# Value stages of two expert layers: twelve seven-product couples in place of nine, and no plain tail

## The chip, the cores and the metric

The kernel runs on one core of one Trainium2 chip. The metric is the device time of one execution in microseconds (us); lower is better. Five engines work side by side, each through its own queue in order: PE (TensorE, matrix products), DVE (VectorE), ACT (ScalarE), POOL (GpSimd) and SP (SyncE, which here only issues DMAs). They wait for one another by semaphores.

## The reference, cut to what matters

A residual stream of 256 tokens by 1024 features passes a mixer, an expert layer, a second mixer, a second expert layer, a third mixer and a gated feed-forward block. The change lies in the two expert layers alone. What they compute, with 8 heads and 128 by 128 = 16384 experts:

```
s1 = einsum('bshd,hnd->bshn', q[..., 0, :], keys[:, 0]); s2 = the same with q[..., 1, :], keys[:, 1]
# the best 16 of each, then the best 16 of their 256 sums: per token 8 x 16 experts and softmax gates
act = gelu(einsum('td,ted->te', ht, u[et]))
out = einsum('te,ted->td', gt * act, v[et])
```

The kernel does not gather. It multiplies all 16384 rows of u by the tokens, scales the results by gates that are zero for the experts that a token did not choose, and multiplies by all rows of v. The rows of v come as 128 pieces of 128 experts by 1024 features, so the value product is a sum over 128 pieces of (256 tokens x 128 experts) times (128 experts x 1024 features).

## The kernel before

Every matrix product is made in three passes of a rounded format: an operand is cut into a high part (ACT copies and rounds it) and a low part (DVE subtracts the high part from the whole); PE then adds high by high, low by high and high by low. A piece of weights goes from DRAM into one of three slots of `ring` (SP), ACT makes `w_hi`, DVE makes `w_lo` (`low`, L1374), and PE uses them. The ring slot is free for SP again once DVE's low part is done; the slot of `w_hi` is free for ACT once PE has used the piece.

**The value stage.** Its first 64 pieces are all plain. While they run, the gates of the second half of the activations are still being built: PE spreads them, DVE multiplies them in (L1875). The second 64 rows, the subject here, are a fixed sequence written out by hand with the numbers `HEAD, COUPLED, BETWEEN, TAIL`. There are `DIRECT` plain pieces d = 0, 1, ... and `COUPLED` couples s = 0, 1, ...; `pair_after(d)` says which couple, if any, follows plain piece d.

- A plain piece (`direct`) is 12 products of 128 x 512 on PE (L2672 to L2674), into banks 4 to 7. For it ACT makes `w_hi` (L666) and the high part of the activations (L1024), and DVE makes `w_lo` (L1374) and the low part of the activations (`chunk`, L1381).
- A couple takes two pieces at once and makes the 2 by 2 block product with 7 block products in place of 8: 21 products of 128 x 512 on PE (L2693 to L2695) in place of 24. They go into banks 0 to 3 and also 4 to 6. Their blocks are sums: DVE makes 7 sums first (`pair_sums`, L1966 to L1976), ACT then makes four high parts (`pair_part` 0 to 3, L1019) and DVE four low parts (L1986). The weights of a couple do not use `ring`; SP loads them into one of two buffers, `pair_raw`.
- The fold: after the last couple, ACT copies bank 0 into `pair_ends` (L1053), DVE makes four sums of it with banks 1 to 3 (L2000 to L2006), and adds them to banks 4 to 7 (L2013) between the last two plain pieces. In the last plain piece PE waits, bank by bank, for these four adds.

**Behind the stage.** ACT makes the high parts of the first two pieces of what comes next (`highs(n[0] + 2)`, L666), and only then copies banks 4 to 7 into `by_token` (L811). PE turns these copies back to features by tokens (L2795), and DVE adds them to the stream (L1469). After the second expert layer the next pieces are `sb_in`. SP's queue there is: the last pieces of v, a wait for the last couple, three tables of the third mixer (512, 256 and 256 KB, which lie where `pair_raw` lay), and then the pieces of `sb_in`. After the first expert layer no table stands in between.

Of the kernel before, what the change touches and what calls it, by code (L numbers as in the profile page):

```python
# [35 lines left out]
PIECE = 1024  # L36
PARTS = 2
UP = 2.0 ** 14
HEAD, COUPLED, BETWEEN, TAIL = 5, 9, 4, 5
DIRECT = HEAD + COUPLED * BETWEEN + TAIL  # L40
CB = 512


CONV_CH, CONV_W = 512, 31
# [29 lines left out]
def build(nc, a, out):  # L74

    ctx = ExitStack()
    with ctx:
# [283 lines left out]

            return g["pair_low"], (4 * COUPLED + 4) * layer + count

        def pair_summed(layer, s, count):

            return g["pair_summed"], 7 * (COUPLED * layer + s) + count

        def unit_bank(u):
            return bank[u % UNITS]
# [46 lines left out]
        def _(sp):  # L416
# [61 lines left out]
            def stream_coupled(layer):  # L478

                k0 = starts[f"v{layer}b"]  # L480
                for d in range(DIRECT):
                    s = pair_after(d - 2)
                    if 0 <= s < COUPLED - 2:
                        sp.wait_ge(*pair_summed(layer, s, 6))
                        sp.wait_ge(*pair_low(layer, 4 * s + 1))
                        load_pair(layer, s + 2)
                    sp.wait_ge(*low_bits(k0 + d - RING))
                    load(a[f"v{layer}"][direct_row(d)], k0 + d)
# [160 lines left out]
        def _(act):  # L649
# [293 lines left out]
            def experts(layer):  # L943
# [57 lines left out]
                def pair_part(s, part):  # L1001

                    b = s % 2
                    acts = big[:, couple_row(s) * T:(couple_row(s) + 2) * T]
                    if s >= 2:
                        act.wait_ge(*pair_free(layer, s - 2, 1 if part == 0 else 2))
                    elif part < 2:
                        act.wait_ge(g["pieces_used"], starts[f"v{layer}"] + (HALF if s else (38, 46)[part]))
                    if part == 0:
                        act.wait_ge(*pair_arrived(layer, s))  # L1010
                        dst, src = pair_hi[b][0], pair_raw[b][:, 0:3 * CB]
                    elif part == 1:
                        act.wait_ge(*pair_summed(layer, s, 6))
                        dst, src = pair_hi[b][1], pair_sum[s % 3]
                    else:
                        act.wait_ge(*pair_summed(layer, s, 7))
                        dst = act_hi[b][:, (part - 2) * 4 * P:(4, 7)[part - 2] * P]
                        src = acts if part == 2 else act_sum[b]
                    A(dst, src, ACT.Copy).then_inc(g["pair_high"], 1)  # L1019
# [20 lines left out]
                for k in range(RING + BODY * loops, HALF):  # L1040
                    highs(first_v + k + 1)
                    v_chunk(k)
                act.wait_ge(g["gated"], 64 * layer + 64)
                for d in range(DIRECT):
                    direct_chunk(d)
                    for ahead, parts in ((3, (0,)), (2, (1,)), (1, (2, 3))):
                        s = pair_after(d + ahead)
                        if s >= 0:
                            for part in parts:
                                pair_part(s, part)  # L1050
                    if d == DIRECT - 3:
                        act.wait_ge(*pair_free(layer, COUPLED - 1))
                        A(pair_ends[:, 0:CB], bank[0][:, :], ACT.Copy).then_inc(g["pair_high"], 1)  # L1053
                n[0] += HALF + DIRECT
                highs(n[0] + 2)
                by_token_out()
# [284 lines left out]
        def _(dve):  # L1341
# [387 lines left out]
            def top16(vals, idx, src, groups, width, every, keep_up):  # L1729
# [15 lines left out]
                for half in range(2):  # L1745
# [5 lines left out]
                    if not half:  # L1751
# [2 lines left out]
                            counted(V.match_replace(row(j), at(vals, j, 0), row(j), NEG_BIG))  # L1754
                        settle()

            def experts(layer):
                q_out = lambda s: b3(big[:, s * 512:(s + 1) * 512], 2)
                raw_norm(1 + 2 * layer, 1, [("low", 2), ("low", 3), ("low", 4), ("root", 0), (q_out, 0), ("low", 5), ("h", 0)]
# [194 lines left out]
                def pair_sums(s):  # L1954

                    raw, out, row = pair_raw[s % 2], pair_sum[s % 3], couple_row(s) * T
                    a11, a21, a12, a22 = (big[:, row + j * P:row + (j + 1) * P] for j in range(4))
                    s2, s1, s4 = (act_sum[s % 2][:, j * P:(j + 1) * P] for j in range(3))
                    b12 = raw[:, 3 * CB:4 * CB].rearrange("p (o n) -> p o n", o=1).to_broadcast([P, 2, CB])
                    dve.wait_ge(g["gated"], 2 * (T // GROUP_T) * (layer + 1))  # L1960
                    dve.wait_ge(*pair_arrived(layer, s))
                    if s < 2:
                        dve.wait_ge(g["pieces_used"], starts[f"v{layer}"] + 32)
                    else:
                        dve.wait_ge(*pair_free(layer, s - 2))
                    V.tensor_tensor(b3(out[:, 0:2 * CB], 2), b12, b3(raw[:, CB:3 * CB], 2), ALU.subtract).then_inc(g["pair_summed"], 1)  # L1966
                    V.tensor_tensor(s1, a21, a22, ALU.add).then_inc(g["pair_summed"], 1)
                    dve.wait_ge(*pair_summed(layer, s, 1))
                    V.tensor_tensor(out[:, 2 * CB:3 * CB], raw[:, CB:2 * CB], out[:, CB:2 * CB], ALU.subtract).then_inc(g["pair_summed"], 1)
                    dve.wait_ge(*pair_summed(layer, s, 2))  # L1970
                    V.tensor_tensor(a21, a21, a11, ALU.subtract).then_inc(g["pair_summed"], 1)
                    V.tensor_tensor(s2, s1, a11, ALU.subtract).then_inc(g["pair_summed"], 1)
                    dve.wait_ge(*pair_summed(layer, s, 3))
                    V.tensor_tensor(out[:, 3 * CB:4 * CB], raw[:, 0:CB], out[:, 2 * CB:3 * CB], ALU.subtract).then_inc(g["pair_summed"], 1)
                    dve.wait_ge(*pair_summed(layer, s, 5))
                    V.tensor_tensor(s4, a12, s2, ALU.subtract).then_inc(g["pair_summed"], 1)  # L1976

                def pair_part(s, part):

                    b = s % 2  # L1980
# [8 lines left out]
                for d in range(DIRECT):  # L1989
                    direct(d)  # L1990
                    if pair_after(d + 3) >= 0:
                        pair_sums(pair_after(d + 3))
                    for ahead, parts in ((2, (0,)), (1, (1,)), (0, (2, 3))):
                        s = pair_after(d + ahead)
                        if s >= 0:
                            for part in parts:
                                pair_part(s, part)
                    if d == DIRECT - 3:
                        dve.wait_ge(*pair_high(layer, 4 * COUPLED + 1))
                        step(V.tensor_tensor(e21, bank[2][:, :], e11, ALU.add))  # L2000
                        settle()
                        step(V.tensor_tensor(e12, bank[1][:, :], e21, ALU.add))
                    if d == DIRECT - 2:
                        settle()
                        step(V.tensor_tensor(e22, bank[3][:, :], e12, ALU.add))
                        step(V.tensor_tensor(e21, bank[3][:, :], e21, ALU.add))  # L2006
                settle()
                for j in range(4):
                    if j < 3:
# [1459 lines left out]
```

## Time and profile before

| what | value |
|---|---|
| three runs | 2190.53 us median (2190.46 to 2191.38) |
| profiled execution | 2193.5 us, of which the span from the first to the last instruction is 2191.8 us |
| PE busy | 2177.8 us, 99% of the span |
| DVE / ACT / POOL busy | 1744.3 / 1247.2 / 721.0 us |
| granted TensorE clock, mean | 0.997 of full speed |

A time of one row is a duration by the profiler; products on PE are pipelined, so that the distance from one start to the next (about 0.23 us for 128 x 512) is what a product costs, not its duration (0.39 us). The second half of the value stage runs from 751.7 to about 920.7 us in the first expert layer and 916.7 us later in the second.

### The profile page before, as it was taken

How to read it: one execution, taken by the hardware profiler on the slowest of the kernel's cores; microseconds unless marked ns; L12 is line 12 of the kernel's file. 1: busy time of each engine (PE TensorE's matmuls, PEld its weight loads, DVE VectorE, ACT ScalarE, POOL GpSimd, SP SyncE). 2: the span in 40 equal slices, each digit the busy share in tenths (PEclk: the TensorE clock that was granted, in tenths of full speed). 3: DMA queues.
4: the chain of work that ended last, by engine and by line, in shares of the span. 5: the costliest groups of instructions: out<-in, count | busy, mean ns of one | idle time of the engine just before them, and what ended most of it. 6: DMA issues, size and time to landing. Idle time of an engine off the chain costs nothing.

```text
span 2191.8 us, 42527 instructions
## 1 busy us (share of the span) xinstructions
PE 2177.8 (99%) x14176; PEld 1897.2 (87%) x14176; DVE 1744.3 (80%) x3418; ACT 1247.2 (57%) x1935; POOL 721.0 (33%) x737
## 2 busy tenths in 40 slices
PE   9999999999999999999999999999999999999999
PEld 8899888888888888888998888888888888999887
DVE  8676885888889999767678778888889987558895
ACT  6555556555444566566565565554445655566764
POOL 1505887333344100002088853324440001530000
PEclk9899999999999999999999999999999999999999
DMA  5254555555565565453545555555655545544654
GB/s 175 97 187 160 186 188 186 171 173 172 180 211 180 186 213 179 144 193 127 182 165 191 186 179 172 172 169 187 212 179 197 207 164 174 167 141 158 186 189 162
DMA packets 109833, 386.08 MB, mean 176 GB/s; under 512 B 12544, under 2 KB 15008, under 8 KB 109472
## 3 DMA queue, kind: packets, MB, share of 16 engines
q1 hardware_dynamic: 106864, 382.34, 52.5%
q10 hardware_dynamic: 2864, 2.36, 0.3%
q8 instruction: 63, 1.03, 0.2%
q14 instruction: 42, 0.34, 0.0%
HBM read 383.46 MB, written 1.06 MB: 175 GB/s over the span
## 4 chain that ended last, share of the span: by engine, by line
PE 92%; DVE 5%; POOL 1%; ACT 1%; issue 1%; DMA 0%; SPq 0%; ACTq 0%; DVEq 0%; POOLq 0%
PE bank L2577 24%; PE bank L2549 13%; PE bank L2629 5%; PE bank L2631 5%; PE bank L2630 5%; PE bank L2672 3%; PE bank L2673 3%; PE bank L2674 3%; PE bank L2465 3%; PE bank L2453 3%; PE bank L2457 3%; PE bank L3036 3%; PE bank L2819 1%; DVE w_lo L1374 1%; PE bank L2694 1%; PE bank L2693 1%
## 5 line engine op out<-in xcount | busy, mean ns | idle before, releaser
L666 ACT ACTIVATE w_hi<-ring 128x1024 fp32r<-128x1024 f32 x663 | 699.4, 1056 | 433.9 <-PE bank L2631 187.6
L1374 DVE TENSOR_TENSOR w_lo<-ring,w_hi 128x1024 fp32r<-128x1024 f32 x512 | 625.2, 1223 | 154.2 <-ACT w_hi L666 152.8
L2577 PE MATMUL bank<-x_parts,w_hi 128*128 128x512 f32 x2320 | 583.1, 393 | 0.3 <-ACT w_hi L666 0.3
L2577 PEld LDWEIGHTS bank<-x_parts,w_hi 128*128 128x128 f32 x2320 | 416.9, 189 | 75.0 <-issue 0.4
L550 POOL TENSOR_TENSOR w_lo<-ring,w_hi 128x1024 fp32r<-128x1024 f32 x151 | 364.2, 2418 | 268.2 <-DVE x_parts L1359 163.1
L562 POOL COPY quads<-sco 128x32 f16 (+1 forms) x256 | 227.7, 918 | 443.9 <-DVE sco L1866 443.8
L2549 PEld LDWEIGHTS bank<-x_parts,w_lo 128*128 128x128 f32 x2368 | 324.4, 190 | 24.9 <-DVE w_lo L1374 2.7
L2549 PE MATMUL bank<-x_parts,w_lo 128*128 128x256 f32 x2368 | 335.7, 283 | 0.2 <-DVE w_lo L1374 0.2
L2629 PE MATMUL bank<-w_hi,x_parts 128*128 128x512 f32 x512 | 201.7, 394 | 0.0
L2631 PE MATMUL bank<-w_lo,x_parts 128*128 128x512 f32 x512 | 199.6, 390 | 0.0
L2630 PE MATMUL bank<-w_hi,x_parts 128*128 128x512 f32 x512 | 199.1, 389 | 0.0
L2453 PE MATMUL bank<-x_parts,w_hi 128*128 128x256 f32 x632 | 157.8, 287 | 0.4 <-ACT x_parts L1237 0.4
L2457 PE MATMUL bank<-x_parts,w_hi 128*128 128x256 f32 x616 | 150.9, 283 | 0.0
L2672 PE MATMUL bank<-w_hi,x_parts 128*128 128x512 f32 x368 | 143.4, 390 | 1.4 <-DVE x_parts L1381 1.4
L2674 PE MATMUL bank<-w_lo,x_parts 128*128 128x512 f32 x368 | 143.2, 389 | 0.0
L2673 PE MATMUL bank<-w_hi,x_parts 128*128 128x512 f32 x368 | 143.2, 389 | 0.0
L1858 DVE TENSOR_TENSOR sco<-iota,quads 128x512 f16<-128x512 f16 (+1 forms) x256 | 130.5, 550 | 7.1 <-POOL quads L562 7.1
L952 ACT ACTIVATE big<-big (+1 forms) x128 | 80.4, 628 | 81.8 <-DVE big L1726 81.8
L2453 PEld LDWEIGHTS bank<-x_parts,w_hi 128*128 128x128 f32 x632 | 120.9, 191 | 6.3 <-ACT big L765 3.2
L1875 DVE SCALAR_TENSOR_TENSOR big<-bank,big 128x512 f32 (+1 forms) x128 | 84.0, 681 | 50.3 <-PE bank L3036 48.7
L956 ACT ACTIVATE big<-bank 128x256 f32<-128x256 f32 x120 | 45.9, 384 | 132.5 <-PE bank L2549 132.5
L2457 PEld LDWEIGHTS bank<-x_parts,w_hi 128*128 128x128 f32 x616 | 118.0, 192 | 0.2
(422 smaller groups left out, 3691.9 us busy)
## 6 DMA issues: line engine op xcount, KB each, us to landing
ring<-u_dram SPq DMA_DIRECT2D x256, 512.0 KB, 3.2
ring<-v_dram SPq DMA_DIRECT2D x220, 512.0 KB, 3.2
ring<-up_dram SPq DMA_DIRECT2D x44, 512.0 KB, 3.4
big<-v_dram SPq DMA_DIRECT2D x36, 512.0 KB, 4.5
ring<-wq_dram SPq DMA_DIRECT2D x32, 512.0 KB, 4.1
ring<-sb_in_dram SPq DMA_DIRECT2D x31, 512.0 KB, 3.3
ring<-od_in_dram SPq DMA_DIRECT2D x25, 512.0 KB, 3.3
ring<-down_dram SPq DMA_DIRECT2D x22, 512.0 KB, 3.2
```

The source lines that it names most:

```text
L550: pool.tensor_tensor(w_lo[:, k % RING, :], ring[:, k % RING, :], w_hi[:, k % RING, :].bitcast(F32), ALU.subtract).then_inc(g["lo_pool"], 1)
L562: last = pool.tensor_copy(dst[:, at + r], v.to_broadcast([P, GROUP_T, QUAD]))
L666: A(w_hi[:, k % RING, :], ring[:, k % RING, :], ACT.Copy).then_inc(g["w_hi_done"], 1)
L1374: V.tensor_tensor(w_lo[:, k % RING, :], ring[:, k % RING, :], w_hi[:, k % RING, :].bitcast(F32), ALU.subtract).then_inc(g["lo_dve"], 1)
L2453: mm(dst, hi[:, rows[c]], xh[:, c, :], start=(c == 0), stop=False)
L2457: mm(dst, hi[:, rows[c]], xl[:, c, :], start=False, stop=False)
L2549: return mm(dst[:, 0:T], lo[:, rows[c]], xh[:, c, :], start=False, stop=False, skip_group_check=True)
L2577: mm(dst[:, :], hi[:, rows[c]], x_both[:, c, :], start=(c == 0), stop=False, skip_group_check=True)
L2629: mm(dst, xh[:, s, t], hi[:, cols], start=opening, stop=False, skip_group_check=True)
L2630: mm(dst, xl[:, s, t], hi[:, cols], start=False, stop=False, skip_group_check=True)
L2631: last = mm(dst, xh[:, s, t], lo[:, cols], start=False, stop=False, skip_group_check=True)
L2672: mm(dst, xh[:, s, t], hi[:, cols], start=False, stop=False, skip_group_check=True)
```

## The change

The sequence of the second half is 4 plain pieces, then 12 couples with 3 plain pieces after each, and no tail: 40 plain pieces and 12 couples in place of 46 and 9. The same 64 rows are covered. Two pieces of code move: ACT makes `w_hi` of the first plain piece before it waits for the last gate, and the copy and the sums of the fold stand behind all plain pieces in ACT's and DVE's queues, where they stood among the last three. The functions that make the sums have new names (`couple_blocks`, `block_sum`, `late_sums`); their seven sums, their order and their waits are those of before.

```diff
-HEAD, COUPLED, BETWEEN, TAIL = 5, 9, 4, 5
+HEAD, COUPLED, BETWEEN, TAIL = 4, 12, 3, 0
 DIRECT = HEAD + COUPLED * BETWEEN + TAIL
+SUMS = ("t13", "s1", "t2", "s3", "s2", "t4", "s4")
...
         # ACT
+                highs(first_v + HALF + 1)
                 act.wait_ge(g["gated"], 64 * layer + 64)
                 for d in range(DIRECT):
                     direct_chunk(d)
...
-                    if d == DIRECT - 3:
-                        act.wait_ge(*pair_free(layer, COUPLED - 1))
-                        A(pair_ends[:, 0:CB], bank[0][:, :], ACT.Copy).then_inc(g["pair_high"], 1)
+                act.wait_ge(*pair_free(layer, COUPLED - 1))
+                A(pair_ends[:, 0:CB], bank[0][:, :], ACT.Copy).then_inc(g["pair_high"], 1)
                 n[0] += HALF + DIRECT
                 highs(n[0] + 2)
                 by_token_out()
...
         # DVE
                 for d in range(DIRECT):
                     direct(d)
                     if pair_after(d + 3) >= 0:
-                        pair_sums(pair_after(d + 3))
+                        late_sums(layer, pair_after(d + 3))
                     for ahead, parts in ((2, (0,)), (1, (1,)), (0, (2, 3))):
                         s = pair_after(d + ahead)
                         if s >= 0:
                             for part in parts:
                                 pair_part(s, part)
-                    if d == DIRECT - 3:
-                        dve.wait_ge(*pair_high(layer, 4 * COUPLED + 1))
-                        step(V.tensor_tensor(e21, bank[2][:, :], e11, ALU.add))
...
+                dve.wait_ge(*pair_high(layer, 4 * COUPLED + 1))
+                step(V.tensor_tensor(e21, bank[2][:, :], e11, ALU.add))
+                settle()
+                step(V.tensor_tensor(e12, bank[1][:, :], e21, ALU.add))
+                settle()
+                step(V.tensor_tensor(e22, bank[3][:, :], e12, ALU.add))
+                step(V.tensor_tensor(e21, bank[3][:, :], e21, ALU.add))
                 settle()
```

What the numbers do to the order shows at three places. First, ACT's queue at the start of the second half, before (L666 makes `w_hi`, L999 and L1024 the high part of the activations, L1019 the first part of couple 0; in brackets what a row waits for):

```order
L666 ACTIVATE w_hi<-ring 128x1024 [waits pieces_used,slot_loaded2]
L999 ACTIVATE x_parts<-big 128x256
L666 ACTIVATE w_hi<-ring 128x1024 [waits pieces_used,slot_loaded0,gated]
L1024 ACTIVATE x_parts<-big 128x256
L666 ACTIVATE w_hi<-ring 128x1024 [waits pieces_used,slot_loaded1]
```

And now:

```order
L667 ACTIVATE w_hi<-ring 128x1024 [waits pieces_used,slot_loaded2]
L1000 ACTIVATE x_parts<-big 128x256
L667 ACTIVATE w_hi<-ring 128x1024 [waits pieces_used,slot_loaded0]
L1025 ACTIVATE x_parts<-big 128x256 [waits gated]
L1020 ACTIVATE parts<-big 128x1536 [waits pair_loaded0,pieces_used]
```

The wait for the gates moved from `w_hi` to the activations behind it, and couple 0 comes one plain piece earlier. Second, DVE's queue around the last low parts of couple 0 (written to `acts_low` and `x_parts`, the latter 128x384), before:

```order
L1374 TENSOR_TENSOR w_lo<-ring,w_hi 128x1024 [waits w_hi_done]
L1381 TENSOR_TENSOR x_parts<-big,x_parts 128x256 [waits ax_hi]
L1986 TENSOR_TENSOR acts_low<-big,x_parts 128x512 [waits pair_high]
L1986 TENSOR_TENSOR x_parts<-x_plain,x_parts 128x384 [waits pair_high]
L1374 TENSOR_TENSOR w_lo<-ring,w_hi 128x1024 [waits w_hi_done]
L1381 TENSOR_TENSOR x_parts<-big,x_parts 128x256 [waits ax_hi]
L1966 TENSOR_TENSOR big<-big 128x1024 [waits pieces_used,pair_loaded1,gated]
```

And now:

```order
L1375 TENSOR_TENSOR w_lo<-ring,w_hi 128x1024 [waits w_hi_done]
L1382 TENSOR_TENSOR x_parts<-big,x_parts 128x256 [waits ax_hi]
L1771 TENSOR_TENSOR big<-big 128x1024 [waits pieces_used,pair_loaded1,gated]
L1771 TENSOR_TENSOR x_plain<-big 128x128
L1771 TENSOR_TENSOR big<-big 128x512 [waits pair_summed]
L1771 TENSOR_TENSOR big<-big 128x128 [waits pair_summed]
L1771 TENSOR_TENSOR x_plain<-x_plain,big 128x128
L1771 TENSOR_TENSOR big<-big 128x512 [waits pair_summed]
L1771 TENSOR_TENSOR x_plain<-big,x_plain 128x128 [waits pair_summed]
L1999 TENSOR_TENSOR acts_low<-big,x_parts 128x512 [waits pair_high]
L1999 TENSOR_TENSOR x_parts<-x_plain,x_parts 128x384 [waits pair_high]
```

The seven sums of couple 1 (L1771) now stand between the last plain piece ahead of couple 0 and couple 0's last low parts, on which PE's couple 0 waits. Third, SP's queue at the end of the second layer's stage, before (`pair_used` is the last couple's end):

```order
L470 DMA big<-v_dram 128x1024 [waits pair_low,pair_summed]
L470 DMA big<-v_dram 128x1024
L420 DMA ring<-v_dram 128x1024 [waits lo_dve] x16
L499 DMA big<-sb_ws_dram 128x1024 [waits pair_used]
L500 DMA big<-sb_bs_dram 128x512
L501 DMA big<-sb_norm_dram 128x512
L420 DMA ring<-sb_in_dram 128x1024 [waits lo_dve] x6
```

And now:

```order
L471 DMA big<-v_dram 128x1024 [waits pair_low,pair_summed]
L471 DMA big<-v_dram 128x1024
L421 DMA ring<-v_dram 128x1024 [waits lo_dve] x8
L500 DMA big<-sb_ws_dram 128x1024 [waits pair_used]
L501 DMA big<-sb_bs_dram 128x512
L502 DMA big<-sb_norm_dram 128x512
L421 DMA ring<-sb_in_dram 128x1024 [waits lo_dve] x6
```

The order is the same, but between the last couple and the stage's end there are now 3 plain pieces in place of 9.

## Rows read from the trace of the kernel before

**Rows 1.** The page: chain that ended last; DMA issues (KB, us to landing).

```profile
PE 92%; DVE 5%; POOL 1%; ACT 1%; issue 1%; DMA 0%; SPq 0%; ACTq 0%; DVEq 0%; POOLq 0%
...
ring<-v_dram SPq DMA_DIRECT2D x220, 512.0 KB, 3.2
```

**Rows 2.** Timeline of PE, first layer: start, duration, line [idle before <- releaser].

```profile
745.42 0.39 PE L2631 MATMUL bank<-w_lo,x_parts 128*128 128x512 f32 x1
...
751.70 0.39 PE L2672 MATMUL bank<-w_hi,x_parts 128*128 128x512 f32 x1
...
763.46 0.47 PE L2672 MATMUL bank<-w_hi,x_parts 128*128 128x512 f32 x1 [0.69 <-DVE x_parts L1381]
...
766.30 0.39 PE L2693 MATMUL bank<-parts,x_parts 128*128 128x512 f32 x1
...
771.06 0.39 PE L2672 MATMUL bank<-w_hi,x_parts 128*128 128x512 f32 x1
...
920.44 0.39 PE L2674 MATMUL bank<-w_lo,x_parts 128*128 128x512 f32 x1
```

**Rows 3.** One line, L2672: what PE waited for (us, times).

```profile
  DVE x_parts L1381: 1.4, 2
```

**Rows 4.** Stretches: length, busy of PE, PEld, DVE, ACT, POOL; granted clock, DMA, GB/s.

```profile
829.00:844.64 15.64, 15.64 (x71) 12.95 (x70) 14.15 (x20) 9.56 (x12) 0.00 (x0) 1.00 0.61 202
```

**Rows 5.** Timeline of DVE from the last gate, first layer.

```profile
746.33 0.69 DVE L1875 SCALAR_TENSOR_TENSOR big<-bank,big 128x512 f32<-128x512 f32 x1
748.15 1.23 DVE L1374 TENSOR_TENSOR w_lo<-ring,w_hi 128x1024 fp32r<-128x1024 f32 x1 [1.12 <-ACT w_hi L666]
...
751.81 1.22 DVE L1966 TENSOR_TENSOR big<-big 128x1024 f32<-128x1024 f32 x1
...
754.96 1.22 DVE L1374 TENSOR_TENSOR w_lo<-ring,w_hi 128x1024 fp32r<-128x1024 f32 x1
...
758.10 1.22 DVE L1374 TENSOR_TENSOR w_lo<-ring,w_hi 128x1024 fp32r<-128x1024 f32 x1
...
759.57 2.28 DVE L1986 TENSOR_TENSOR sums_low<-big,parts 128x2048 fp32r<-128x2048 f32 x1
...
763.24 0.68 DVE L1986 TENSOR_TENSOR acts_low<-big,x_parts 128x512 fp32r<-128x512 f32 x1
...
764.31 1.22 DVE L1374 TENSOR_TENSOR w_lo<-ring,w_hi 128x1024 fp32r<-128x1024 f32 x1
```

**Rows 6.** Timeline of ACT at the last gate, first layer.

```profile
747.06 1.06 ACT L666 ACTIVATE w_hi<-ring 128x1024 fp32r<-128x1024 f32 x1 [2.50 <-DVE big L1875]
```

**Rows 7.** Timeline of DVE: the four adds of the fold, first layer.

```profile
916.17 2.67 DVE L2013 TENSOR_TENSOR bank<-bank,big 128x512 f32<-128x512 f32 x4 [0.74 <-PE bank L2674]
```

**Rows 8.** Timeline of SP at the end of the second layer's stage.

```profile
1824.03 0.44 SPq L499 DMA_DIRECT2D big<-sb_ws_dram  x1
...
1826.37 11.79 SPq L420 DMA_DIRECT2D ring<-sb_in_dram  x5
```

**Rows 9.** DMA issues there, the first table: KB each, us to landing.

```profile
big<-sb_ws_dram SPq DMA_DIRECT2D x1, 512.0 KB, 4.5
```

**Rows 10.** The same for the first piece of `sb_in` (1826 to 1828 us).

```profile
ring<-sb_in_dram SPq DMA_DIRECT2D x1, 512.0 KB, 4.8
```

**Rows 11.** Timeline of ACT at the end of the second layer's stage.

```profile
1832.19 1.06 ACT L666 ACTIVATE w_hi<-ring 128x1024 fp32r<-128x1024 f32 x1 [1.35 <-PE bank L2674]
1834.91 1.06 ACT L666 ACTIVATE w_hi<-ring 128x1024 fp32r<-128x1024 f32 x1 [1.66 <-PE bank L2674]
1835.87 2.29 ACT L811 ACTIVATE big<-bank 128x512 f32<-128x512 f32 x4
```

**Rows 12.** Timeline of PE there: the 16 turns behind the stage.

```profile
1837.54 1.96 PE L2795 MATMUL bank<-ident,big 128*128 128x128 f32 x16
```

**Rows 13.** Stretches: an early one, and the one behind the second layer's stage.

```profile
90.00:100.00 10.00, 10.00 (x32) 7.92 (x32) 2.16 (x6) 3.23 (x4) 0.00 (x0) 0.53 0.01 2
...
1837.40:1860.00 22.60, 22.42 (x185) 22.04 (x185) 21.23 (x37) 15.89 (x28) 5.16 (x7) 1.00 0.49 151
```

More of the change, by code:

```diff
@@ L362, in pair_low, with sums_done @@
             return g["pair_low"], (4 * COUPLED + 4) * layer + count
-        def pair_summed(layer, s, count):
-            return g["pair_summed"], 7 * (COUPLED * layer + s) + count
+        def sums_done(layer, s, sum_at):
+            return g["pair_summed"], 7 * (COUPLED * layer + s) + SUMS.index(sum_at) + 1
         def unit_bank(u):
@@ L483, in stream_coupled @@
                     if 0 <= s < COUPLED - 2:
-                        sp.wait_ge(*pair_summed(layer, s, 6))
+                        sp.wait_ge(*sums_done(layer, s, "t4"))
                         sp.wait_ge(*pair_low(layer, 4 * s + 1))
@@ L1012, in pair_part @@
                     elif part == 1:
-                        act.wait_ge(*pair_summed(layer, s, 6))
+                        act.wait_ge(*sums_done(layer, s, "t4"))
                         dst, src = pair_hi[b][1], pair_sum[s % 3]
                     else:
-                        act.wait_ge(*pair_summed(layer, s, 7))
+                        act.wait_ge(*sums_done(layer, s, "s4"))
                         dst = act_hi[b][:, (part - 2) * 4 * P:(4, 7)[part - 2] * P]
@@ L1755, in top16, with couple_blocks, block_sum, late_sums @@
                         settle()
+            def couple_blocks(s):
+                raw, out, row = pair_raw[s % 2], pair_sum[s % 3], couple_row(s) * T
+                b21, b22, b11, b12 = (raw[:, j * CB:(j + 1) * CB] for j in range(4))
+                t13, t1, t2, t4 = b3(out[:, 0:2 * CB], 2), out[:, CB:2 * CB], out[:, 2 * CB:3 * CB], out[:, 3 * CB:4 * CB]
+                b12_twice = b12.rearrange("p (o n) -> p o n", o=1).to_broadcast([P, 2, CB])
+                a11, a21, a12, a22 = (big[:, row + j * P:row + (j + 1) * P] for j in range(4))
+                s2, s1, s4 = (act_sum[s % 2][:, j * P:(j + 1) * P] for j in range(3))
+                return {"t13": (t13, b12_twice, b3(raw[:, CB:3 * CB], 2)), "t2": (t2, b22, t1), "t4": (t4, b21, t2),
+                        "s1": (s1, a21, a22), "s3": (a21, a21, a11), "s2": (s2, s1, a11), "s4": (s4, a12, s2)}
+            def block_sum(blocks, name):
+                V.tensor_tensor(*blocks[name], ALU.add if name == "s1" else ALU.subtract).then_inc(g["pair_summed"], 1)
+            def late_sums(layer, s):
+                blocks = couple_blocks(s)
+                dve.wait_ge(g["gated"], 2 * (T // GROUP_T) * (layer + 1))
+                dve.wait_ge(*pair_arrived(layer, s))
+                if s >= 2:
+                    dve.wait_ge(*pair_free(layer, s - 2))
+                else:
+                    dve.wait_ge(g["pieces_used"], starts[f"v{layer}"] + 32)
+                block_sum(blocks, "t13")
+                block_sum(blocks, "s1")
+                dve.wait_ge(*sums_done(layer, s, "t13"))
+                block_sum(blocks, "t2")
+                dve.wait_ge(*sums_done(layer, s, "s1"))
+                block_sum(blocks, "s3")
+                block_sum(blocks, "s2")
+                dve.wait_ge(*sums_done(layer, s, "t2"))
+                block_sum(blocks, "t4")
+                dve.wait_ge(*sums_done(layer, s, "s2"))
+                block_sum(blocks, "s4")
             def experts(layer):
@@ L1952, in direct @@
                     chunk(k0, d, lambda k, i: big[:, direct_row(k) * T:(direct_row(k) + 1) * T])
[L1954 to L1976, printed above, removed]
                 def pair_part(s, part):
@@ L1997, in experts @@
                                 pair_part(s, part)
-                    if d == DIRECT - 3:
-                        dve.wait_ge(*pair_high(layer, 4 * COUPLED + 1))
-                        step(V.tensor_tensor(e21, bank[2][:, :], e11, ALU.add))
[L2001 to L2006, printed above, removed]
+                dve.wait_ge(*pair_high(layer, 4 * COUPLED + 1))
[5 more added lines that the diff above has]
+                step(V.tensor_tensor(e21, bank[3][:, :], e21, ALU.add))
                 settle()
```

## The prediction, made before the run

> **What bounds the kernel now.** I read the chain that ended last first: PE holds 92% of it, DVE 5% [rows 1], so a change pays only as far as it takes time out of PE's queue, and costs wherever it makes PE wait. PE's timeline gives the price of its work: the 21 products of couple 0 start at 766.30 and the next plain piece at 771.06, so one product costs 4.76 / 21 = 0.2267 us, a couple 4.76 and a plain piece of 12 products 2.72 [rows 2]. The stretch of one period in the middle of the stage shows who is near PE: in the 15.64 us of a couple and four plain pieces (4.76 + 10.88) PE never stops, DVE is busy for 14.15 and ACT for 9.56 [rows 4]. DVE is the second bound, and the change takes plain pieces from between the couples, where DVE catches up. PE waits for DVE once per layer, near the start: the row at 763.46, 1.4 us by the profile in both layers [rows 2, 3]. By the price of a product, PE was free at 4 pieces after 751.70, at 762.58, so that wait is 0.88 us.
>
> **The change, part by part.**
>
> *Products removed.* Per layer 46 x 12 + 9 x 21 = 741 products become 40 x 12 + 12 x 21 = 732. Check on before: 741 x 0.2267 + 0.88 = 168.9 us, and the rows run from 751.70 to 920.44 + 0.23, which is 169.0 [rows 2]. Nine products fewer are 2.04 us per layer, 4.08 for both. The work is on the chain, so it counts in full unless PE waits more.
>
> *DVE at the start.* Its rows from the first sums on follow one another without a gap, and price each step by the distance of starts [rows 5]: seven sums 754.96 - 751.81 = 3.15; a plain piece 759.57 - 758.10 = 1.47; a plain piece and part 0, 758.10 - 754.96 = 3.14; part 1 and a plain piece, 763.24 - 759.57 = 3.67; parts 2 and 3, 764.31 - 763.24 = 1.07. A couple costs DVE 3.15 + 1.67 + 2.20 + 1.07 = 8.09. Before, DVE idled 1.12 us after the last gate, since ACT's `w_hi` waited for that gate until 747.06 [rows 5, 6]. Moved ahead of the gate, `w_hi` needs only the piece three back, which PE ended at 745.42 + 0.39 = 745.81 [rows 2]; it is done near 746.9, so DVE goes on at the gate's end, 747.02 [rows 5]. From there, in the new order: plain 1.47, sums of couple 0 3.15, plain and part 0 3.14, plain and part 1 3.67, plain 1.47, sums of couple 1 3.15, parts 2 and 3 of couple 0 1.07: together 17.12, so 764.14. PE follows 0.22 after the point at which DVE could start its next row (before: DVE's next row 763.24, PE's 763.46 [rows 2, 5]), so couple 0 starts at 764.36. PE's work ahead of it is four pieces, to 762.58: it waits 1.78 us, of which 747.02 + 12.90 + 0.22 - 759.86 = 0.28 stand ahead of the fourth plain piece (12.90 is the sum up to it) and the rest ahead of the couple. That is 0.90 more than before. The early `w_hi` is worth its 1.13 us within this sum: without it all of DVE's steps would shift. The wait grows because couple 0 comes one piece earlier and because the sums of couple 1 stand before couple 0's last low parts. Bounds: 0.88 if DVE's steps hid as before, 2.9 if the early `w_hi` gained nothing. Net per layer 2.04 - 0.90 = 1.14, for both 2.28.
>
> *DVE in the loop.* A period is now three plain pieces and a couple: PE 3 x 2.72 + 4.76 = 12.92, DVE 3 x 1.47 + 8.09 = 12.50. DVE gains 0.42 us per period, so couple 1 waits for nothing, and the cover grows to some 4 us by the last couple. ACT is no bound: even its 9.56 [rows 4] stays under 12.92 with a plain piece less. The bytes per row of v are the same, so the DMA rate (202 GB/s) hardly moves. I cost the loop at nothing; what covers it is 0.42 us, 3%.
>
> *The fold.* Call T the start of the first plain piece behind the last couple. PE then runs three pieces: to T + 2.72, 5.44, 8.16. DVE's low parts of these are done before T, by the cover above. ACT copies one bank and DVE makes four sums, each a tile of 128 x 512 as in the four adds that take 2.67 [rows 7]; at 0.7 each with the copy they end near T + 3.7. The adds wait for the second piece's first bank, T + 3.4 + 0.2, and end near T + 6.4; PE needs the last at T + 7.5. Nothing, with about 1 us to spare; without that cover each us late is a us of PE, per layer.
>
> *The queue behind the second layer.* Here the change costs. Before, T would be 8.16 before the end of the stage; the turns begin at 1837.54, 0.16 after the last product, so T is 1829.22 [rows 12]. SP issued the first table at 1824.03 and the first piece of `sb_in` at 1826.37, well before T [rows 8], because the last couple was nine pieces back. ACT made the two `w_hi` at T + 2.97 and T + 5.69, on PE's release, not on DMA, and copied the banks from T + 6.65 [rows 11]; the turns followed 1.67 later. Now SP waits for the last couple, which ends at T + 0.2. Behind that wait stand the tables and all of `sb_in`; behind `sb_in`'s arrival stand ACT's two `w_hi`; behind those, ACT's four copies, for which PE's turns wait. Landing: a load of 512 KB takes 3.2 us when it goes alone [rows 1], so the first table lands near T + 3.4. Before, it landed at 1824.03 + 4.5 = 1828.53 and the first piece at 1826.37 + 4.8 = 1831.17 [rows 8 to 10]: 2.64 us for the 1 MB between. So the first piece lands near T + 6.1 and the second, half of that later, near T + 7.4. The second `w_hi` starts then in place of T + 5.69, and copies and turns shift by 7.4 - 5.7 = 1.7 us. In that time PE has nothing else to do. Bounds: 0 if the pieces don't queue behind the tables; at the loop's 202 GB/s, 2.6 us per 512 KB, the second lands at T + 11.2 and the loss is 5.5. I take 1.7: its rate is that of the same four transfers. In the first layer no table stands there; the loss is 0.
>
> The Trainium skill ("DMA: Bandwidth & Descriptors", "Anatomy of one DMA") gives a DMA about 2.0 us fixed and bytes at 436 GB/s. By it the 2 MB land at about T + 7.1, and the loss is 1.4: the sum would be 0.3 lower. The trace's alone-time of 3.2 us for 512 KB agrees with it.
>
> **Sum.** -4.08 + 1.80 + 1.7 = -0.6 us. On the profiled execution the span goes from 2191.8 to 2191.2 and, with the 1.7 around it, its time from 2193.5 to 2192.9. It stands 3.0 above the median of the runs, so I put the same difference there: 2190.53 - 0.58, or 2190.0.
>
> **The rivals.** Within 0.2% is within 4.4 us; that is about what a measurement of this kernel can tell from no change.
>
> 1. *The tail costs nothing*: the pieces of `sb_in` arrive before ACT asks. For it: SP's queue is empty then, and the tables are short. Against: 1 MB stands ahead of them in the same queue. Time: 2190.53 - 2.28 = 2188.2.
> 2. *DVE becomes the bound, and the kernel slower.* Place: the loop. Its margin is 0.42 of 12.92 us, and before, DVE idled 15.64 - 14.15 = 1.5 us in each period [rows 4]. If x us of waits come back into DVE's period, PE pays (x - 0.42) in each of 24 periods. It decides from x = 0.44 on (24 x 0.02 = 0.5 eats the gain); with x = 0.8 it costs 9 us: 2199. Against: when DVE was late, in the rows from 751.81 on, it ran without a gap [rows 5].
> 3. *The tail's queue is slow*, as the loop's rate: 2190.0 + 3.8 = 2193.8. Against: the same bytes moved faster here before.
> 4. *The change brings its full products*, with a first wait no longer than before and no tail cost: 2190.53 - 4.08 = 2186.4. Against: the order of DVE's rows.
> 5. *The hole costs clock.* PE idles 1.7 us longer behind the second layer. The granted clock fell to 0.53 in an early stretch where PE had few products, and was 1.00 behind this stage [rows 13]. At 0.53 for 10 us the price is 10 x 0.47 = 4.7: 2194.7. Against: one hole, filled by 16 turns before and work behind. The Trainium skill ("TensorE: Matmul & The Clock Gate", "Why this matters for your kernels") asks for no idle gaps between bursts, since the array falls back to half clock; no row here shows a single short hole doing that.
>
> **How the numbers follow.** Forecast 0.57, rival 1 0.17, rival 2 0.07, rival 3 0.10, rival 4 0.06, rival 5 0.03. Forecast, rival 1 and most of the slower tails make the range: 2187.9 to 2192.8 leaves out rivals 2, 4 and 5 and half of 3, under 2 in 10. Faster by over 0.2% needs rival 4 with more on top (the waits of before gone too): 0.03. Slower by over 0.2% is rival 2 with x over 0.63, and rival 5 at its full price: 0.07. Within: 0.90.
>
> **What would show it.** Right: PE's products in each second half 732, with 1.8 us of waits ahead of the fourth plain piece and couple 0 and none later; DVE without a gap from the last gate until well into the couples; `w_hi` of the first plain piece starting before the gate's end; at the end of the second layer, ACT's second `w_hi` waiting for a DMA of `sb_in`, and the turns starting about 1.9 us after the last product, against 0.16 in the first layer. Wrong: waits of PE at later couples (rival 2), ACT at that place released by PE (rival 1), a last add of the fold that PE waits for, or a clock under 1.00 behind the stage.

## The result, and the profile after

The changed kernel takes 2192.07 us (median of 22 runs, 2188.99 to 2197.11); the kernel before, run beside it, 2189.11 us (22 runs, 2187.23 to 2195.01). The ratio is 1.0013, with a 95% interval of 1.0007 to 1.0019: some 2.8 us slower, where 0.6 faster was predicted. The time lies inside the predicted range and within 0.2%, but it moved the other way.

The profiled execution after has a span of 2189.5 us, shorter than the 2191.8 of before, and this must be set right first. The early stretch with few products ran longer at the low clock in the execution of before. The view of stretches, of before and then of after (columns as in [rows 4]):

```profile
96.00:100.00 4.00, 4.00 (x14) 3.20 (x14) 1.06 (x4) 2.00 (x2) 0.00 (x0) 0.50 0.02 4
```

```profile
96.00:100.00 4.00, 4.00 (x23) 3.31 (x23) 0.88 (x3) 3.05 (x4) 0.00 (x0) 1.00 0.02 4
```

It differs among the eleven profiles here, and between the two of the changed kernel (3.4 us at 0.50 in one, none in the other). So I compare the traces from the first plain product of the first layer's second half on: 751.70 before [rows 2], 747.59 after. From there to the end the kernel before takes 2191.8 - 751.70 = 1440.10 us, the changed one 2189.5 - 747.59 = 1441.91: 1.81 longer. Four pieces of it are the first layer's half stage up to its turns ("L1"), the work from there to the second half stage, that half stage ("L2"), and what follows the second turns ("behind"):

| | L1 | between | L2 | behind |
|---|---|---|---|---|
| before | 169.13 | 747.56 | 169.15 | 354.26 |
| after | 167.91 | 747.58 | 170.96 | 355.46 |

The first layer gains 1.22 us (predicted 1.14). The second should do the same and loses 1.81: 3.03 us went into a hole ahead of the turns (predicted 1.7). Behind the turns stand another 1.20 us that no term of the sum had.

**The start.** PE's timeline, first layer: first plain product, fourth piece, couple 0.

```profile
747.59 0.39 PE L2683 MATMUL bank<-w_hi,x_parts 128*128 128x512 f32 x1
...
756.03 0.47 PE L2683 MATMUL bank<-w_hi,x_parts 128*128 128x512 f32 x1
...
760.15 0.50 PE L2704 MATMUL bank<-parts,x_parts 128*128 128x512 f32 x1 [1.12 <-DVE x_parts L1999]
```

Against [rows 2]: couple 0 stands 12.56 us behind the first product (predicted 764.36 - 751.70 = 12.66). Four pieces take 10.88, so PE waits 1.68, of which 756.03 - 747.59 - 8.16 = 0.28 stand ahead of the fourth piece. DVE's timeline from the last gate shows why:

```profile
742.22 0.69 DVE L1912 SCALAR_TENSOR_TENSOR big<-bank,big 128x512 f32<-128x512 f32 x1
742.89 1.23 DVE L1375 TENSOR_TENSOR w_lo<-ring,w_hi 128x1024 fp32r<-128x1024 f32 x1
...
744.37 1.22 DVE L1771 TENSOR_TENSOR big<-big 128x1024 f32<-128x1024 f32 x1
...
755.80 1.22 DVE L1771 TENSOR_TENSOR big<-big 128x1024 f32<-128x1024 f32 x1
...
758.95 0.68 DVE L1999 TENSOR_TENSOR acts_low<-big,x_parts 128x512 fp32r<-128x512 f32 x1
...
760.02 1.22 DVE L1375 TENSOR_TENSOR w_lo<-ring,w_hi 128x1024 fp32r<-128x1024 f32 x1
```

The gap of 1.12 behind the gate [rows 5] is gone, and from there to 760.02 DVE works for 17.13 us (predicted 17.12). The 3.15 us from 755.80 are the sums of couple 1; couple 0's last low parts, for which PE waits, stand behind them.

PE's waits of the whole execution, by line (us, times, longest), have no other line of the couples or plain pieces (L2683 to L2685, L2704 to L2706): DVE did not become the bound in the loop.

```profile
PE bank L2806 <- ACT big L812: 3.0, 1, 3.0
PE bank L2704 <- DVE x_parts L1999: 2.2, 2, 1.1
```

**The hole.** SP's timeline behind the second stage, and the DMA issues there (KB, us from issue to landing); they answer to [rows 8 to 10].

```profile
1822.88 0.33 SPq L500 DMA_DIRECT2D big<-sb_ws_dram  x1
...
1824.20 17.77 SPq L421 DMA_DIRECT2D ring<-sb_in_dram  x6
```

```profile
big<-sb_ws_dram SPq DMA_DIRECT2D x1, 512.0 KB, 3.5
ring<-sb_in_dram SPq DMA_DIRECT2D x1, 512.0 KB, 6.0
big<-sb_bs_dram SPq DMA_DIRECT2D x1, 256.0 KB, 3.7
big<-sb_norm_dram SPq DMA_DIRECT2D x1, 256.0 KB, 5.2
```

ACT and then PE at that place (timelines; against [rows 11, 12]):

```profile
1830.20 1.06 ACT L667 ACTIVATE w_hi<-ring 128x1024 fp32r<-128x1024 f32 x1 [6.71 <-DMA ring<-sb_in_dram]
1831.47 1.06 ACT L667 ACTIVATE w_hi<-ring 128x1024 fp32r<-128x1024 f32 x1 [0.21 <-DMA ring<-sb_in_dram]
1832.43 2.04 ACT L812 ACTIVATE big<-bank 128x512 f32<-128x512 f32 x4
```

```profile
1830.62 0.39 PE L2685 MATMUL bank<-w_lo,x_parts 128*128 128x512 f32 x1
...
1834.04 1.97 PE L2806 MATMUL bank<-ident,big 128*128 128x128 f32 x16 [3.03 <-ACT big L812]
```

The last product ends its step at 1830.85, so T is 1830.85 - 8.16 = 1822.69. ACT's two `w_hi` wait for DMA, as predicted, but from T + 7.5 and T + 8.8 on, in place of T + 6.1 and T + 7.4. "Hole" below is the time from the last product's step to the turns: 3.19 here, 0.17 in the first layer and in both layers of before.

### The profile page after: what moved, and what is told of

It is laid out like the page before. It is cut to its first block, busy times and chain, and to the rows that moved or that the text cites. A ratio compares the mean times of both kernels' runs of the same rounds, so it can differ in the third digit from the quotient of the medians.

```text
span 2189.5 us, 42545 instructions
## 1 busy us (share of the span) xinstructions
PE 2170.7 (99%) x14158; PEld 1890.3 (86%) x14158; DVE 1773.1 (81%) x3460; ACT 1256.0 (57%) x1935; POOL 720.1 (33%) x737
## 4 chain that ended last, share of the span: by engine, by line
PE 89%; DVE 7%; POOL 1%; DMA 1%; issue 1%; ACT 1%; SPq 0%; DVEq 0%; ACTq 0%; POOLq 0%
PE bank L2588 24%; PE bank L2560 13%; PE bank L2640 5%; PE bank L2642 5%; PE bank L2641 5%; PE bank L2476 3%; PE bank L2464 3%; PE bank L2685 3%; PE bank L2683 3%; PE bank L2684 3%; PE bank L2468 3%; PE bank L3047 3%; PE bank L2704 2%; PE bank L2706 2%; PE bank L2705 2%; DVE w_lo L1375 2%
## 5 line engine op out<-in xcount | busy, mean ns | idle before, releaser
L667 ACT ACTIVATE w_hi<-ring 128x1024 fp32r<-128x1024 f32 x651 | 686.4, 1055 | 429.3 <-PE bank L2642 186.6
L1375 DVE TENSOR_TENSOR w_lo<-ring,w_hi 128x1024 fp32r<-128x1024 f32 x500 | 610.3, 1223 | 120.8 <-ACT w_hi L667 120.6
L2640 PE MATMUL bank<-w_hi,x_parts 128*128 128x512 f32 x512 | 201.7, 394 | 0.0
L2642 PE MATMUL bank<-w_lo,x_parts 128*128 128x512 f32 x512 | 199.6, 390 | 0.0
L2641 PE MATMUL bank<-w_hi,x_parts 128*128 128x512 f32 x512 | 199.1, 389 | 0.0
L2683 PE MATMUL bank<-w_hi,x_parts 128*128 128x512 f32 x320 | 124.7, 390 | 0.2
L2685 PE MATMUL bank<-w_lo,x_parts 128*128 128x512 f32 x320 | 124.5, 389 | 0.0
L2684 PE MATMUL bank<-w_hi,x_parts 128*128 128x512 f32 x320 | 124.5, 389 | 0.0
```

The costliest lines, as they stand in the source:

```text
L667: A(w_hi[:, k % RING, :], ring[:, k % RING, :], ACT.Copy).then_inc(g["w_hi_done"], 1)
L1375: V.tensor_tensor(w_lo[:, k % RING, :], ring[:, k % RING, :], w_hi[:, k % RING, :].bitcast(F32), ALU.subtract).then_inc(g["lo_dve"], 1)
L2640: mm(dst, xh[:, s, t], hi[:, cols], start=opening, stop=False, skip_group_check=True)
L2641: mm(dst, xl[:, s, t], hi[:, cols], start=False, stop=False, skip_group_check=True)
L2642: last = mm(dst, xh[:, s, t], lo[:, cols], start=False, stop=False, skip_group_check=True)
L2683: mm(dst, xh[:, s, t], hi[:, cols], start=False, stop=False, skip_group_check=True)
```

## The experiments

The theory after the result: the order of DVE's steps makes the first wait, and the bytes of the three tables ahead of `sb_in` make the hole. Rivals: the wait for the last couple makes the hole, whatever stands behind it; or something else in the new sequence does. All but the second kernel start from the changed one. Each was timed in 5 rounds (11 runs; 10 for the longer hole) beside the kernel before, whose medians were 2189.39 (first four kernels), 2189.13 (next three) and 2189.25 us (last two).

| kernel | L1 | L2 | hole | behind | median us | ratio (95%) |
|---|---|---|---|---|---|---|
| tables behind `sb_in` | 167.92 | 167.92 | 0.17 | 354.71 | 2189.21 | 0.9996 (0.9987-1.0005) |
| before, tables late | 169.15 | 172.49 | 3.52 | 355.27 | 2193.82 | 1.0018 (1.0009-1.0027) |
| tables behind, low parts first | 166.46 | 166.46 | 0.17 | 355.42 | 2184.85 | 0.9981 (0.9972-0.9990) |
| late `w_hi` | 169.06 | 172.29 | 3.40 | 355.31 | 2194.06 | 1.0017 (1.0008-1.0026) |
| wait kept, tables behind | 167.94 | 167.94 | 0.17 | 355.47 | 2188.57 | 0.9996 (0.9987-1.0005) |
| one table ahead | 167.94 | 169.11 | 1.37 | 355.50 | 2187.95 | 0.9997 (0.9988-1.0006) |
| changed, again | 167.92 | 171.14 | 3.39 | 356.45 | 2191.32 | 1.0014 (1.0005-1.0024) |
| longer hole | 167.94 | 173.50 | 5.75 | 356.26 | 2194.96 | 1.0024 (1.0015-1.0033) |
| low parts first alone | 166.46 | 169.14 | 2.85 | 355.83 | 2188.20 | 0.9994 (0.9984-1.0004) |

**Tables behind.** The wait and the tables move behind the first run of `sb_in`.

```diff
-                if name == "v1b":
+                if name == "sb_in":
                     sp.wait_ge(*pair_free(1, COUPLED - 1))
                     sp.dma_start(s_ws, a["sb_ws"]).then_inc(g["sb_tables_loaded"], 16)
```

> The changed kernel with one edit: SP waits for the last couple and loads the three tables behind the first three pieces of sb_in, not ahead of them. Theory (the tables' wait holds sb_in, sb_in holds ACT, ACT holds PE's turns): ACT's second w_hi there is released by PE again, the hole of 3.0 us ahead of the turns falls to about 0.2, the second layer's half stage from its first plain product to the first turn falls from 170.95 to about 167.9 us, as in the first layer; the time is 2.4 us under the kernel before (about 0.999). Rival (the hole only shows a loss that sits elsewhere, in DVE or in the clock): another wait of 2 to 3 us takes its place within the next 50 us and the time stays 1 to 3 us above the kernel before.

The hole is gone and both half stages are equal. Between the profiles the gain over the kernel before is 1440.10 - 1438.12 = 1.98 us (2.4 was expected). The median is only 0.2 under it; its interval (-2.8 to +1.1 us) holds the expected gain, and no change too.

**Before, with late tables.** The kernel before, its tables held back to where the change has them.

```diff
-                    sp.wait_ge(*pair_free(1, COUPLED - 1))
+                    sp.wait_ge(g["pieces_used"], starts["v1b"] + DIRECT - 3)
```

> The kernel before with one edit: SP's wait ahead of the three tables asks for the third-last plain piece's predecessor, so that the tables are issued 8.2 us before the stage's end, as in the changed kernel; nothing else is changed. Theory: the same hole, 3 us ahead of the turns of the second layer, half stage 169.15 to about 172.2 us, time 3 us above the kernel before. Rival (the couples' own traffic or a late DVE makes the landing late): no hole or less than 1 us, time within 1 us of before.

Without anything else of the change, the hole stands there: the couples, the fold and the early `w_hi` have no part in it. PE's waits:

```profile
PE bank L2795 <- ACT big L811: 3.4, 1, 3.4
```

**Tables behind, low parts first.** The first kernel, and DVE's sums of the next couple behind the low parts of the one at hand:

```diff
                     direct(d)
-                    if pair_after(d + 3) >= 0:
-                        late_sums(layer, pair_after(d + 3))
                     for ahead, parts in ((2, (0,)), (1, (1,)), (0, (2, 3))):
...
                                 pair_part(s, part)
+                    if pair_after(d + 3) >= 0:
+                        late_sums(layer, pair_after(d + 3))
```

> As e1_tables_behind, and DVE makes parts 2 and 3 of a couple ahead of the next couple's seven sums. Theory (the wait ahead of couple 0 is DVE's queue, with 3.15 us of sums in it): couple 0's wait falls from about 1.3 to under 0.3 us, each half stage falls by about 1.2 to 166.4 to 166.7 us, no later wait appears, time 4.5 to 5 us under the kernel before. Rival (DVE as a whole is the bound, its order does not matter): the wait moves to couple 1 or later, the half stages stay at 167.9 us.

It beats both kernels, by 4.5 us against before. PE's timeline has the couple right behind the piece:

```profile
756.91 0.39 PE L2685 MATMUL bank<-w_lo,x_parts 128*128 128x512 f32 x1
757.14 0.39 PE L2704 MATMUL bank<-parts,x_parts 128*128 128x512 f32 x1
```

So 1.46 us per layer was the order of DVE's steps alone. Couple 0 starts 11.25 us behind the first plain product (757.14 - 745.89), in place of 12.56.

**Late `w_hi`.** The changed kernel without the early copy.

```diff
-                highs(first_v + HALF + 1)
                 act.wait_ge(g["gated"], 64 * layer + 64)
```

> The changed kernel without the early w_hi of the first plain piece (ACT makes it behind the last gate again). Theory (DVE's queue from the last gate on is the bound of the first 20 us): all of DVE's steps start 1.1 us later, PE's waits at the start grow by 1.1 us in each layer, half stage of the first layer from 167.91 to 169.0 us, time 2.2 us above the changed kernel. Rival (the early w_hi changes nothing, since the activations behind it wait for the same gate): half stage within 0.3 us of 167.91.

L1 grows by 1.15 (the working had 1.13), and PE's timeline has the stall of before ahead of the fourth piece again:

```profile
755.36 0.47 PE L2682 MATMUL bank<-w_hi,x_parts 128*128 128x512 f32 x1 [0.67 <-DVE x_parts L1381]
...
759.48 0.50 PE L2703 MATMUL bank<-parts,x_parts 128*128 128x512 f32 x1 [1.13 <-DVE x_parts L1998]
```

**Wait kept, tables behind.** The first kernel moved the wait too; this one leaves it.

```diff
                     sp.wait_ge(*pair_free(1, COUPLED - 1))
+                if name == "sb_in":
                     sp.dma_start(s_ws, a["sb_ws"]).then_inc(g["sb_tables_loaded"], 16)
```

> The changed kernel with the wait for the last couple where it is, but the three tables issued behind the first run of pieces of sb_in. Theory (the bytes of the tables ahead of sb_in make the hole): the first piece of sb_in is then issued 0.2 us behind T (the end of the last couple), lands near T + 3.7 (the first table's 3.5 us), the second 1.25 later near T + 5.0, which is ahead of the 5.69 at which PE releases the slot of ACT's second copy: the hole goes from 3.19 back to 0.17, and the second layer's half stage to 167.9. Rival (the wait itself makes the hole, however little stands behind it): the second half stage stays over 170. Median near that of the variant with the tables behind and no wait, 3.0 us under the changed kernel's.

The wait alone costs nothing. ACT's timeline: the first piece comes 3.2 us behind its issue at 1824.09, and the second copy waits for PE, as in [rows 11].

```profile
1827.30 1.06 ACT L668 ACTIVATE w_hi<-ring 128x1024 fp32r<-128x1024 f32 x1 [2.61 <-DMA ring<-sb_in_dram]
1829.60 1.06 ACT L668 ACTIVATE w_hi<-ring 128x1024 fp32r<-128x1024 f32 x1 [1.23 <-PE bank L2686]
```

**One table ahead.** 512 KB ahead of `sb_in`, the other two tables behind.

```diff
                     sp.dma_start(s_ws, a["sb_ws"]).then_inc(g["sb_tables_loaded"], 16)
+                if name == "sb_in":
                     sp.dma_start(s_bs, a["sb_bs"]).then_inc(g["sb_tables_loaded"], 16)
```

> The changed kernel with one table (512 KB) behind the wait and ahead of sb_in, the other two (256 KB each) behind sb_in. A dose between. Theory (bytes in one queue): first table at T + 3.7, first piece of sb_in 1.25 later at T + 5.0, the second at T + 6.2, which is 0.5 behind the 5.69: hole 0.17 + 0.5 = 0.7 us. Rival (the two small tables cost more than their bytes, as the last of them landed 2 us behind the one before it): the hole is still near 0.7, but three quarters of the 3.19 are gone with half of the bytes; if the hole is by bytes alone from 3.19 at 1 MB at 1.25 us per 512 KB, it is 1.9.

Between the two readings: 1.20 us over the 0.17. ACT's copies, by its timeline, start at T + 5.70 and T + 6.95 (T is 1822.77 by the last product at 1830.70), the theory's 5.0 and 6.2 with 0.7 more on both:

```profile
1828.47 1.06 ACT L668 ACTIVATE w_hi<-ring 128x1024 fp32r<-128x1024 f32 x1 [4.91 <-DMA ring<-sb_in_dram]
1829.72 1.06 ACT L668 ACTIVATE w_hi<-ring 128x1024 fp32r<-128x1024 f32 x1 [0.20 <-DMA ring<-sb_in_dram]
```

With 0, 512 and 1024 KB ahead, ACT's first copy starts 3.4, 5.7 and 7.5 us behind T (for the first, T is 1831.83 + 0.23 - 8.16 = 1823.90): the first table costs some 2.3, the two small ones 1.8. These are single profiles, and the landing of the first load varies: here the first table took 4.2 us from issue to landing, against 3.5 in the first profile after, and that alone is the 0.7 on both copies. Loads and bytes rise together in these kernels, so no run tells what a load costs apart from its bytes.

**The changed kernel again.**

> The changed kernel once more, beside the two others on one chip. Theory: the profile shows the hole of 3.0 to 3.5 us again, and the second half stage near 171; the time is 1.0 to 4.0 us over the kernel before. What stands behind the turns of the second layer (355.46 us in the first profile, 354.26 in the kernel before) tells whether the 1.2 us there belong to the change (over 355.3 again) or come and go (under 354.8).

The hole is back, 3.39 us. What follows the turns took 356.45, 0.99 more than in the first profile of the same kernel. Stretches of 2 us from the turns on show where that comes from:

```profile
1832.55:1834.55 2.00, 2.00 (x15) 2.00 (x16) 1.30 (x3) 0.96 (x3) 0.00 (x0) 0.80 0.87 279
1834.55:1836.55 2.00, 2.00 (x11) 2.00 (x10) 1.97 (x4) 2.00 (x6) 0.62 (x3) 0.50 0.52 190
1836.55:1838.55 2.00, 2.00 (x17) 2.00 (x15) 2.00 (x6) 2.00 (x4) 1.35 (x3) 0.84 0.03 8
1838.55:1840.55 2.00, 2.00 (x19) 2.00 (x18) 2.00 (x4) 1.81 (x4) 0.00 (x0) 1.00 0.00 0
```

The granted clock fell to 0.50, the 1.2 GHz level, behind the hole: (0.20 + 0.50 + 0.16) x 2 = 1.72 us at full clock are missing. In the first profile of this kernel the same stretches have 1.00:

```profile
1834.00:1836.00 2.00, 1.96 (x16) 1.73 (x16) 1.27 (x3) 0.96 (x3) 0.00 (x0) 1.00 0.91 305
```

The fall costs less than that in time, and a later step measures it: ACT issues a swap of keys (L1204), a DMA whose distance from the first turn is 20.46 or 20.47 us in the seven profiles without a fall, before and after among them. Here it is 1853.96 - 1832.55 = 21.41, so the fall cost 0.94 us:

```profile
1853.96 1.17 ACTq L1204 DMA_DIRECT2D big<-big  x2
```

Without these 0.94 us, 355.5 are left behind the turns, as in the first profile: the 1.2 us there came again.

**A longer hole.** One more wait ahead of the tables, to see whether the clock goes with the hole.

```diff
                     sp.wait_ge(*pair_free(1, COUPLED - 1))
+                    sp.wait_ge(g["pieces_used"], starts["v1b"] + DIRECT - 2)
```

> The changed kernel with one more wait ahead of the tables: for the first of the three plain pieces behind the last couple, which ends 2.72 us later less what the order of the steps shifts, 2.5 in all. Theory A (the hole costs its own length, and sometimes PE's clock too: the profile of the repeat of the changed kernel granted 0.50 for 3.4 us behind its 3.39 us hole, the first profile 1.00 throughout): the hole is 5.7 us, the half stage 173.5, the median 2.5 us or more above the changed kernel's, and in the profile the clock falls to 0.50 behind the hole for 3 us or more, at some 1.6 us. Theory B (the clock's fall in the repeat had nothing to do with the hole): the granted clock stays 1.00 from the hole to 30 us behind it, and what follows the turns takes 355.5.

As theory A has it: hole 5.75, half stage 173.50, and the clock low. It fell within the hole, at 1835.71, and stayed low for 4.8 us behind it; the swap is issued 22.10 us behind the first turn, 1.63 later than at full clock. Two stretches behind the hole:

```profile
1837.74:1839.74 2.00, 2.00 (x10) 2.00 (x11) 0.69 (x1) 0.50 (x2) 0.00 (x0) 0.50 0.93 258
1839.74:1841.74 2.00, 2.00 (x11) 2.00 (x10) 1.67 (x3) 2.00 (x6) 0.00 (x0) 0.50 0.46 186
```

**Low parts first alone.** DVE's order mended as above, the tables where the change has them.

> The changed kernel with the steps on VectorE in the order low parts first, sums behind, and the three tables where the change has them. Theory (the two faults of the change are independent, and add): no wait of PE at couple 0, 166.46 us in the first layer's half stage (166.46 in the variant with both mended, 167.92 with the tables alone), 166.46 + 3.0 to 3.3 in the second, median 2.9 us under the changed kernel's, near the kernel before. Rival (a PE that reaches the tail sooner waits longer there, since DMA sets the end): the second layer keeps 171. A third look at the clock behind a hole of 3.2 to 3.5 us: 0.50 for some 3 us, or 1.00.

The two faults add: 166.46 in the first layer, 169.14 in the second. The median is 3.1 and 3.9 us under the changed kernel's two. The hole is 2.85, a little shorter, and the clock falls behind it (the same stretches):

```profile
1830.40:1832.40 2.00, 2.00 (x12) 2.00 (x13) 1.25 (x2) 0.95 (x3) 0.00 (x0) 0.64 0.93 289
1832.40:1834.40 2.00, 2.00 (x12) 2.00 (x11) 1.68 (x4) 2.00 (x6) 0.09 (x1) 0.50 0.46 180
```

## Why the prediction was wrong

**Products, start of the queue, loop, fold: right.** Net 1.14 us per layer was predicted, 1.22 measured; the first wait 1.78 against 1.68, its 0.28 ahead of the fourth piece to the hundredth. The early `w_hi` was put at 1.13 and is worth 1.15. PE waits for no later couple, and the first layer's turns follow as before, so loop and fold cost nothing. Rival 2 (DVE the bound) is refuted. Rival 4, the full 4.08, failed on the order of DVE's steps and on the tail: with both mended the half stages are 2.67 and 2.69 us shorter.

**The step that failed is the size of the queue behind the second layer.** The mechanism was as written, and four kernels show it: no hole without the tables ahead, with the wait or without; a hole in the kernel before when its tables come late; half the bytes, 1.20 of 3.02. But the step put the landing together from pieces of two chains: the 3.2 us of a load alone, and the 2.64 us between the landings of the first table and the first piece in rows of before. From the first table's landing (1822.88 + 3.5 = 1826.38) to the first piece's (1830.20) it was 3.82 here. So the term 1.7 should have been 3.02. Rival 3, which took the loop's slower rate, had 5.5 for it.

From the first table's issue to the first piece's landing the rows of before have 1831.17 - 1824.03 = 7.14 [rows 8, 10], and here it is 7.32. Taken whole, that puts the second piece at T + 0.2 + 7.1 + 1.3 = T + 8.6 and the loss at 2.9; the sum would have been -4.08 + 1.80 + 2.9 = +0.6. That this comes so near is partly luck. In the kernel before, SP issued a piece of v 0.38 us ahead of the first table (landing at 1827.22), and the first piece of `sb_in` not at once behind the tables; in the changed kernel the queue was empty. The six profiles with all three tables ahead of `sb_in` in an empty queue have 7.0 to 7.7 us for it. Why such a chain is slower than its pieces is open.

The Trainium skill's formula ("DMA: Bandwidth & Descriptors", "Anatomy of one DMA"), which that page gives for DMAs issued by GpSimd, was 0.3 further off: an estimate of T + 7.1 by it, T + 8.8 measured.

Even with 2.9 in its place the sum is 2.2 us short of the measured +2.8. The rest lies behind the turns, which the sum put at nothing: the clock and a wait.

**Rival 5 was right about the mechanism, and was dismissed too fast.** One short hole can cost the clock. Of five profiles with a hole of 2.85 to 3.52 us, three show 0.50 behind it (the changed kernel again, before with late tables, low parts first alone) and two show 1.00; the one of 5.75 shows 0.50; of the five with 0.17 or 1.37, none does. The three falls put off the swap by 0.94 to 0.98 us; at that price, three in five make about 0.6 us on average, an estimate from few profiles. The runs agree that falls are more frequent with the hole: in kernels with a hole over 2.8 us 7 of 76 runs have a mean clock of 1.000, in the four others 17 of 44, in the kernel before 24 of 81 (the early stretch counts in all of them). The Trainium skill ("TensorE: Matmul & The Clock Gate", "Why this matters for your kernels") asks for no idle gaps between bursts: these traces agree for gaps of 2.85 us and more, not each time. The prediction priced the fall at 4.7 us, five times too much, and gave it 0.03, since [rows 13] show 1.00 behind a stage that had no such hole.

**A wait that no term had.** Behind the turns PE waits for an ACT copy queued behind the swap of keys, a DMA of 2 x 64 KB. ACT's timeline, of before and then of after:

```profile
1858.00 1.17 ACTq L1203 DMA_DIRECT2D big<-big  x2
...
1862.34 0.63 ACT L1209 ACTIVATE big<-big 128x512 f32<-128x512 f32 x1 [0.55 <-DMA big<-big]
```

```profile
1854.51 1.17 ACTq L1204 DMA_DIRECT2D big<-big  x2
...
1859.97 0.63 ACT L1210 ACTIVATE big<-big 128x512 f32<-128x512 f32 x1 [1.68 <-DMA big<-big]
```

ACT's wait for it is 0.55 and 0.67 us in the two profiles with the old sequence, 0.93 to 1.81 in the nine others, and PE waits up to 1.0 by it. Less the clock's cost, what stands behind the turns is 354.3 us in the two profiles with the old sequence, 355.5 in both of the changed kernel and 354.6 to 355.5 in the seven others. The issue stands at the same distance from the turns (1854.51 - 1834.04 = 20.47, and 20.46 before). Why it lands later is open; no run here changes it alone.

**The account.** -2.4 (products less the first waits) + 3.0 to 3.2 (hole) + 0.6 (clock, on average) + 0.3 to 1.2 (swap; 1.2 in both profiles of the changed kernel) = +1.5 to +2.6 us; measured +2.8, with an interval of +1.5 to +4.2. The hole was isolated by experiments. The clock's share rests on how often it fell behind holes in a few profiles, and the swap's cause is not shown.

## What to carry to other kernels

When a change moves an event on which a load waits, follow the queue behind that load, and price the landing of the last transfer by one measured chain from first issue to last landing that starts from the same state of the queue, not by pieces of two chains. A loader's wait is free or dear by the loads that stand between it and what the next stage needs first: order those loads by who asks first. And put the steps for which PE waits now ahead of those that serve the couple after. With both mended, this change gained some 4.5 us in place of losing 2.8.

## What the runs showed of the hardware

- Idle holes of PE of 2.85 to 3.52 us were followed by a granted clock of 0.50 in three of five profiles; 1.7 us at full clock were missing, and the work behind came 0.94 to 0.98 us later. Within the hole of 5.75 us the clock fell too; behind holes of 0.17 and 1.37 us it never did. The same kernel showed both outcomes.
- Issued into a queue that had run empty, the first 512 KB landed in 3.2 to 4.2 us. In the seven profiles in which both of ACT's copies waited for DMA, the copy of the second 512 KB piece of `sb_in` started 1.25 to 1.35 us behind that of the first. Ahead of `sb_in` the chain lost time at no fixed load: `sb_norm` (256 KB) landed about 2 us behind the 256 KB ahead of it in the first profile after (1823.73 + 5.2 against 1823.25 + 3.7), but 0.7 us in "low parts first alone", where instead the first piece of `sb_in` came 2.0 us behind it, against 1.3.
- The low clock in the early stretch lasts longer in some executions: the first product of the half stage, ahead of which these kernels are alike, stood between 745.77 (late `w_hi`) and 751.70 us (before) in the profiles. Spans of single profiles don't compare until that is set aside.
